# Last stage of an encoder layer: a new order of the expert chunks, the last two chunks in halves, the root's table and half of the centring placed elsewhere

**Trace summary.** How to read it: one execution, slowest core, us unless ns; L and a number is a source line. 1 busy time by engine, 2 the same in 40 slices (tenths; PEclk the granted TensorE clock), 3 DMA queues, 4 the chain that set the end, 5 groups by cost and what they waited for, 6 DMA issues and landing times.

```text
span 946.5 us, 10194 instructions; the slowest of 8 cores (939.1 to 946.5 us)
## 1 busy us (share of the span) xinstructions
PE 672.7 (71%) x3460; PEld 326.8 (35%) x3460; DVE 310.8 (33%) x615; ACT 211.8 (22%) x421; POOL 199.5 (21%) x171
## 2 busy tenths in 40 slices
PE   0666669799999999997855953433725549998874
PEld 0221014555725553222312312433615326432321
DVE  3201001300322111002012478977889993000003
ACT  0730041210101101020002215899409203000000
POOL 4000000000000000000000034888213481554510
PEclk9985558768788887999976985777766869999997
DMA  8999999999999999999999999999999999999991
GB/s 239 333 334 341 336 335 328 341 334 333 291 313 337 340 336 342 321 337 343 342 322 342 341 331 332 336 342 329 323 343 337 336 327 337 336 331 328 332 301 31
DMA packets 46300, 305.09 MB, mean 322 GB/s; under 512 B 8692, under 2 KB 8692, under 8 KB 9230
## 3 DMA queue, kind: packets, MB, share of 16 engines
q1 hardware_dynamic: 25005, 181.17, 57.4%
q0 software_dynamic: 19712, 121.30, 38.4%
q10 hardware_dynamic: 1532, 1.97, 0.7%
HBM read 325.21 MB, written 0.52 MB: 344 GB/s over the span
## 4 chain that ended last, share of the span: by engine, by line
DMA 36%; PE 32%; DVE 13%; issue 12%; POOL 4%; ACT 1%; SPq 1%; DVEq 1%; ACTq 0%; POOLq 0%
DMA slot<-w_ada 18%; DMA gathered<-peer_v,index 7%; PE ps L1159 5%; PE ps L1236 5%; DMA slot<-w_in 5%; PE ps L1378 4%; DVE gathered L978 4%; PE ps L1330 4%; DMA gathered<-peer_u,expert 3%; PE ps L1520 3%; DMA slot<-w_out 3%; POOL gathered L506 3%; PE ps L1215 2%; PE ps L1507 2%; DVE junk L1004 1%
## 5 line engine op out<-in xcount | busy, mean ns | idle before, releaser
L506 POOL DMA_INDIRECT gathered<-peer_u,expert x64 | 111.7, 1746 | 620.6 <-DVEq L969 527.2
L1159 PE MATMUL ps<-slot,cond_pad 128*32 128x512 f32 x704 | 124.2, 826 | 77.1 <-DMA slot<-w_ada 77.1
L978 DVE SCALAR_TENSOR_TENSOR gathered<-gathered,u_twice 128x2048 f32<-128x2048 f32 x64 | 144.5, 2291 | 17.6 <-DMA gathered<-peer_u,expert 10.9
L1520 PE MATMUL ps<-gathered,w_slot 128*64 128x512 f32 x512 | 114.8, 601 | 16.3 <-DMA gathered<-peer_v,index 14.3
L514 POOL DMA_INDIRECT gathered<-peer_v,index x64 | 71.6, 1119 | 73.7 <-PE ps L1520 54.6
L1159 PEld LDWEIGHTS ps<-slot,cond_pad 128*32 128x32 f32 x704 | 22.0, 128 | 151.8 <-issue 151.1
L1520 PEld LDWEIGHTS ps<-gathered,w_slot 128*64 128x64 f32 x512 | 42.4, 138 | 87.7 <-issue 87.2
L654 ACT ACTIVATE hot<-iota,minus_id 128x128 f32<-128x128 f32 x176 | 53.2, 388 | 10.0 <-DVEq L1008 6.9
L1115 DVE TENSOR_TENSOR z<-ps,g_row 128x512 f32<-128x512 f32 x2 | 1.4, 682 | 132.7 <-PE ps L1520 132.7
L717 DVE TENSOR_TENSOR mods<-ps,mods 128x512 f32<-128x512 f32 x6 | 4.1, 691 | 122.6 <-PE ps L1159 121.9
L1236 PE MATMUL ps<-slot,y_t 128*64 128x512 f32 x128 | 33.3, 677 | 15.4 <-DMA slot<-w_out 8.5
(11 more groups left out here) (291 smaller groups left out, 751.1 us busy)
## 6 DMA issues: line engine op xcount, KB each, us to landing
slot<-w_ada SPq DMA_DIRECT2D x88, 1024.0 KB, 21.3
slot<-w_in SPq DMA_DIRECT2D x44, 1024.0 KB, 20.0
slot<-w_out SPq DMA_DIRECT2D x16, 1024.0 KB, 28.4
slot<-w_q SPq DMA_DIRECT2D x16, 1024.0 KB, 33.6
gathered<-w_ada POOLq DMA_DIRECT2D x8, 1024.0 KB, 19.3
xn<-x_nat SPq DMA_DIRECT2D x4, 1024.0 KB, 13.2
slot<-w_kt SPq DMA_DIRECT2D x4, 1024.0 KB, 18.9
sk_t<-subkeys ACTq DMA_DIRECT2D x1, 1024.0 KB, 12.1
```

What stands on the lines that cost most here:

```text
L506: pool.indirect_dma_start(gathered[s][:, :], None, pu_d[:, :], bass.IndirectOffsetOnAxis(ap=expert[:, j:j + 1], axis=0)).then_inc(gathered ...
L978: dve.scalar_tensor_tensor(gathered[s][:, :], gathered[s][:, :], 1.0, u2_twice[:, :], ALU.mult, ALU.mult, accum_out=dots[:, j:j + 1]).then ...
L1159: mm = pe.matmul(ps[32 * c:32 * c + 32, ADA_BANK, :], cond_pad[:, k, :], w[:, c, :], start=k == 0, stop=k == KD - 1)
L1520: mm = pe.matmul(outs[c], w_slot[:, chunk, :], gathered[s][:, c * CH:(c + 1) * CH], start=j == 0, stop=j == CHUNKS - 1)
```

**Timings so far.**

- median of 3 runs: 940.12 us (939.84 to 942.72)
- the profiled execution's own time: 947.99 us
- span of its slowest core (core 4): 946.5 us
- spans of cores 0 to 7: 941.2, 940.9, 944.3, 939.3, 946.5, 943.6, 939.1, 940.7 us
- PE, DVE, ACT, POOL busy on core 4: 71%, 33%, 22%, 21% of the span
- moved by DMA on core 4: 305.09 MB, 322 GB/s over the span

**Task.**

```python
qh = (ut @ wq).reshape(T, 8, 2, 128)
scores = jnp.einsum('thpd,hpnd->thpn', qh, subkeys)      # 2 x 128 keys per head
top_s, top_i = lax.top_k(scores, 16)
...                                                      # the 16 best of 16 x 16 pairs
expert = i1 * 128 + i2                                   # 8 heads x 16 experts per token
gate = softmax(best_s)
act = gelu(einsum('pd,phkd->phk', u, pu[expert]))
out = einsum('phk,phkd->pd', gate * act, pv[expert])     # <- the stage of this change
x = LN_2(alpha * x + gate2 * out)                        # <- and this
```

**Patch.** The chunk order: chunks 8 to 19 first, then 20 to 63 in bit-reversed order, then 0 to 7. The last two positions (chunks 6 and 7) are no longer done chunk by chunk: TensorE does quarters 0 and 2 of chunk 6, four unread matmuls, quarters 0 and 2 of chunk 7 (which finish `y0`), quarters 1 and 3 of chunk 6, quarters 1 and 3 of chunk 7 (which finish `y1`). ACT does a Square and a Sqrt on one column, unread, after it has copied `g2_row`. In the tail the first half of the columns is centred (line 1124 of before) between the addition of epsilon and the reciprocal. x lies in memory tile by tile, each tile 1 MB in one piece, where before each of the 128 rows of a tile lay 32 KB from the next.

```diff
+LAST_CHUNKS, G_SLOTS = 8, 12
+CHUNK_ORDER = (list(range(LAST_CHUNKS, LAST_CHUNKS + G_SLOTS)) + [c for c in CHUNK_ORDER if c >= LAST_CHUNKS + G_SLOTS]
+               + list(range(LAST_CHUNKS)))
...
-    x_nat = dram("x_nat", [P, NT, D])
+    x_nat = dram("x_nat", [NT, P, D])
...
-                sp.dma_start(xn[:, n, :], x_nat[:, n, :]).then_inc(x_in[n], 16)
+                sp.dma_start(xn[:, n, :], x_nat[n]).then_inc(x_in[n], 16)
...
             kept_row("g2r", row_kept["g2"], g2_row)
+            order.link(act.activation(acts[:, 0:1], g2_row[:, 0:1], ACT.Square))
+            order.link(act.activation(acts[:, 0:1], acts[:, 0:1], ACT.Sqrt))
             root(5, 1)
...
-            def root(n, width, rows=P):
+            def root(n, width, rows=P, meanwhile=None):
                 order.settle()
                 dve.tensor_scalar(rstd[0:rows, 0:width], mv[0:rows, 0:width, 1], LN_EPS, None, ALU.add
                                   ).then_inc(sqrt_asked, 1)
+                if meanwhile:
+                    meanwhile()
                 dve.wait_ge(sqrt_made, n)
...
-            folded_root(5, "fold_z2")
-            dve.wait_ge(ln_kept, 8)
-            for j in range(2):
+            def centre(j):
                 own = slice(j * CH, (j + 1) * CH)
                 order.link(dve.scalar_tensor_tensor(z2[:, own], z2[:, own], folded[:, 0:1], ln2w_row[:, own],
                                                     ALU.subtract, ALU.mult))
+
+            dve.wait_ge(ln_kept, 8)
+            folded_root(5, "fold_z2", lambda: centre(0))
+            for j in range(2):
+                own = slice(j * CH, (j + 1) * CH)
+                if j:
+                    centre(j)
...
+            def keep_busy(name, n):
+
+                unread = claim(name)
+                for _ in range(n):
+                    pe.matmul(unread, ident[:, :], hot[0][:, 0:LOOK, :].rearrange("p t n -> p (t n)"), start=True, stop=True)
...
+            def add_rows(chunk, columns):
+                s = GATHER[("v", chunk)] % G_SLOTS
+                for c in columns:
+                    mm = pe.matmul(outs[c], w_slot[:, chunk, :], gathered[s][:, c * CH:(c + 1) * CH],
+                                   start=chunk == CHUNK_ORDER[0], stop=chunk == CHUNK_ORDER[-1])
+                return mm
+
             for j, chunk in enumerate(CHUNK_ORDER):
...
-                for c in (0, 2, 1, 3):
...
+                if j < CHUNKS - 2:
+                    add_rows(chunk, (0, 2, 1, 3)).then_inc(summed, 1)
+                elif j == CHUNKS - 2:
+                    add_rows(chunk, (0, 2))
+                    keep_busy("fold_z2", HOLD)
                 if j == ROW_CHUNK:
                     spread_mod("g2r", "g2")
+            finish(add_rows(CHUNK_ORDER[-1], (0, 2)))
+            add_rows(CHUNK_ORDER[-2], (1, 3))
+            finish(add_rows(CHUNK_ORDER[-1], (1, 3)))
             fold_stats("fold_z2", 3)
```

More of the change, by code:

```diff
@@ L71 @@
 EARLY = 4
-BUSY = 8
+BUSY, HOLD = 8, 4
 G2_FIRST = 8
@@ L147 @@
 CHUNK_ORDER = [sum((n >> b & 1) << 5 - b for b in range(6)) for n in range(CHUNKS)]
+LAST_CHUNKS, G_SLOTS = 8, 12
+CHUNK_ORDER = (list(range(LAST_CHUNKS, LAST_CHUNKS + G_SLOTS)) + [c for c in CHUNK_ORDER if c >= LAST_CHUNKS + G_SLOTS]
+               + list(range(LAST_CHUNKS)))
 GATHERS += [("v", c) for c in CHUNK_ORDER]
 GATHER = {name: n for n, name in enumerate(GATHERS)}
-G_SLOTS = 12
 AT_RANK, AT_LOOK, AT_PLACE, AT_HOT, AT_INDEX = 31, 33, 41, 43, 52
@@ L717, in ada_row, with folded_root @@
                 dve.tensor_tensor(row, ps[:, ADA_BANK, :], row, ALU.add).then_inc(row_made, 1)
-            def folded_root(n, asked):
+            def folded_root(n, asked, meanwhile=None):
                 order.settle()
@@ L727, in folded_root @@
                                                     ALU.mult, ALU.add))
-                root(n, 1)
+                root(n, 1, meanwhile=meanwhile)
             def row_stats(z, n, rows=P):
@@ L1491, in _ @@
                 add_late_ada(k)
-            unread = claim("y1")
+            def keep_busy(name, n):
+                unread = claim(name)
+                for _ in range(n):
+                    pe.matmul(unread, ident[:, :], hot[0][:, 0:LOOK, :].rearrange("p t n -> p (t n)"), start=True, stop=True)
             pe.wait_ge(dotted, PICKS - 3)
-            for _ in range(BUSY):
-                pe.matmul(unread, ident[:, :], hot[0][:, 0:LOOK, :].rearrange("p t n -> p (t n)"), start=True, stop=True)
+            keep_busy("y1", BUSY)
             pe.wait_ge(wgt_split, 1)
             finish(pe.matmul(claim("wt")[:, 0:OWN], split[:, 2, :], pair[:, :], start=True, stop=True))
-            for _ in range(2):
-                pe.matmul(unread, ident[:, :], hot[0][:, 0:LOOK, :].rearrange("p t n -> p (t n)"), start=True, stop=True)
+            keep_busy("y1", 2)
             for g in range(OWN // GROUP):
@@ L1514, in _ @@
             outs = [claim(f"y{c}")[i * OWN:(i + 1) * OWN, :] for i in range(2) for c in range(2)]
+            def add_rows(chunk, columns):
[4 more added lines that the diff above has]
+                return mm
             for j, chunk in enumerate(CHUNK_ORDER):
                 n = GATHER[("v", chunk)]
-                s = n % G_SLOTS
-                pe.wait_ge(gathered_in[s], 16 * (n // G_SLOTS + 1))
-                for c in (0, 2, 1, 3):
[L1520 to L1525, removed]
+                pe.wait_ge(gathered_in[n % G_SLOTS], 16 * (n // G_SLOTS + 1))
+                if j < CHUNKS - 2:
[3 more added lines that the diff above has]
+                    keep_busy("fold_z2", HOLD)
                 if j == ROW_CHUNK:
                     spread_mod("g2r", "g2")
+            finish(add_rows(CHUNK_ORDER[-1], (0, 2)))
+            add_rows(CHUNK_ORDER[-2], (1, 3))
+            finish(add_rows(CHUNK_ORDER[-1], (1, 3)))
             fold_stats("fold_z2", 3)
@@ L1548 @@
     shared = {
-        "x_nat": x.reshape(NT, P, D).transpose(1, 0, 2),
+        "x_nat": x.reshape(NT, P, D),
         "c": np.asarray(c)[0].reshape(KD, P).T,
```

**Outcome.** Change in run time: -0.47%.

The changed kernel runs in 0.9953 of the time before (95% interval 0.9932 to 0.9975), so 0.2 to 0.7% faster: 2.4 to 6.4 us of 940. Two later measurements of the same two kernels gave 0.9969 (0.9949 to 0.9988) and 0.9977 (0.9958 to 0.9997). The forecast was 936.2 of 940.12, a ratio of 0.9958. The plain medians, 937.81 us after and 940.36 before, hold some disturbed executions, which the ratios leave out.

The account below looks back on a forecast made before the run. The prediction took the 16 DMA engines to bound the kernel almost to the end. Banks -2.3, root -1.6 and x 0 gave -3.9 us, 940.12 to 936.2; own range 934.7 to 937.4, overall range 933.0 to 940.2.

Parts of the forecast that it names:

- The bound and the last landing: DMA is full almost to the end, so reordering the same chunks leaves the last landing at 925.4 us on core 4.
- three microseconds behind the engines' last packet: End of the chunks: the last gather lands at 925.4 us on core 4, the DMA engines ending at about 922.4.
- a sign of being wrong: In the changed profile, a last landing moved by more than 1 us either way would show the prediction wrong.
- The middle: 44 chunks, 23.7 full: 76 us of DMA against 76 of TensorE; no idle DMA, bounds 0 to +3 us.
- the case of the dry queue: Rival: DMA runs dry in the middle, the last byte comes up to 3 us later, 939.2 us; chance 0.08.
- The root: Tail after the epsilon: table load gone, centring ahead of the reciprocal; last row operation at +2.9 instead of +4.55, -1.6 us.
- x: Front: x in one piece brings 0, bounds 0 to -2.1 us; rival that it pays, 934.1 us, chance 0.08.
- The banks: Last landing to aggregation: 6.9 us instead of 9.2 on a core like 0, -2.3 us, bounds 1.8 to 3.2.
- let chunk 6 land 3.2 us ahead of chunk 7: Last two chunks: assumed landing spacing, from 1.049 MB at 330 GB/s; y0 then ready 2.3 us after the last landing.
- the unread matmuls are themselves late: Ahead of the last chunk: four take 3.54 us; without them y0 would be ready at +1.1, so they cost 1.2.
- the second case: Rival: the gain at the banks is eaten and only the root's is left, 938.1 us; chance 0.22.
- The case in which it falls and the change is slower: Rival: TensorE's clock falls while waiting for each of the last chunks; +3.7 us, 943.8 us; chance 0.08.

Follow-up runs that it names:

- e1: The kernel before with only x's memory layout changed, each tile of 128 rows in one piece of 1 MB; 0.9993 of before.
- e2: The kernel before with only the root's edits: its table loaded ahead and the first half centred ahead of the reciprocal; 0.9996 of before.
- e6_again: The changed kernel, unaltered, measured a second time; 0.9969 of before.
- e5: The kernel before with only the new chunk order, all chunks whole and no unread matmuls at the end; 0.9965 of before.
- e7: The changed kernel with chunk 6 done whole and without the four unread matmuls, only the last chunk in two pairs; 0.9964 of before.
- e11: The changed kernel with chunk 6 whole and no unread matmuls at the end, measured a second time on another chip; 0.9942 of before.
- e4: The changed kernel without the four unread matmuls ahead of the last chunk, the last two chunks still in halves; 0.9955 of before.
- e9_hold8: The changed kernel with eight unread matmuls instead of four; a single time of 939.0 us.
- e10_after: The changed kernel, unaltered, measured a third time, beside the version with chunk 6 whole; 0.9977 of before.

**Why the prediction was right, and where it was not.**

**The bound and the last landing: right.** The argument was that DMA is full to the end, so an order of the same chunks can't bring the last byte forward. From 256 MB moved to the last landing it is 148.3 us in e1 and 148.2 in e2, with the old order, and 147.6 to 149.0 in the nine profiles with the new one (150.3 in the slower execution before). The landings that the prediction worked out, 925.4 on core 4 and 920.8 on core 0, stand in the records at 925.4 and 920.9. Only the "three microseconds behind the engines' last packet" is not so: the last packets of 8 KB end at 925.1 and 920.5, 0.3 to 0.4 us ahead of the landing. The engines thin out and do not stop at once: on core 0 their share is 0.26 in 916 to 920 and still 0.03 in the next 4 us. Counted from the span's start the last landing on core 0 did move, from 920.9 to 915.4, which the prediction had named as a sign of being wrong; but with the old order it stands at 917.3 in e1 and 914.6 in e2, so executions differ that much by themselves.

**The middle: right.** DMA stayed at 1.00; the case of the dry queue did not occur.

**The root: right, a little larger.** Forecast -1.6, measured -1.78, on every core of every kernel that has it. The reciprocal starts 0.98 us after the epsilon (forecast 1.0), and the next row operation 0.27 after it, where 0.35 was taken.

**x: right as far as seen.** No gain in e1, and x's pieces land as with the old layout.

**The banks: right in sign, and the size missed.** The step that failed is "let chunk 6 land 3.2 us ahead of chunk 7". That was the steady pace of the stage, 1.049 MB at 330 GB/s. The last two landings are 913.0 and 915.4 on core 0, and 2.4 to 2.5 us apart on nearly every core; this is below even the lower bound of 2.7 that the prediction drew from core 4. The trace of before already had it: its last two full chunks, positions 60 and 62, land 2.48 to 2.75 us apart on the eight cores. The spacing acts as the sum has it: on core 2 of e6_again the two land 3.15 us apart, and the aggregation stands at +7.39, 0.7 earlier than on the other seven. Of the +8.09 that was measured against the forecast +6.8 (2.26 + 4.57; the text rounds to 6.9), 0.75 come from this spacing. The other 0.5 is TensorE's sum: forecast 5.46 from the landing to y0, measured 918.94 - 912.97 = 5.97, namely 0.14 + 1.07 for the start and the first pair, 3.63 for the unread matmuls, 1.04 for the second pair and 0.09 to DVE's start. DVE's 4.57 us were as forecast. The other end was right for core 0, 9.2 us against 9.16 in the records, but core 0 is not typical: the mean of the three profiles with the old order is 8.88. So the banks brought 8.88 - 8.08 = 0.8 us and not 2.3. What lay behind that was named in the prediction, that the unread matmuls are themselves late, and sized at 1.2 us; they cost 2.2.

**The sum.** By rows the change brings 1.78 + 0.8 = 2.6 us, and the forecast was 3.9. That would be 937.5 of the 940.12, between the forecast and the 938.1 of the second case, in which the gain at the banks is eaten; it lies just outside the forecast's own range, whose stated ends, 934.7 and 937.4, are a little wider than its bounds give (934.9 and 937.0). The three timings say 0.47, 0.31 and 0.23%: 4.4, 2.9 and 2.2 us, with intervals from 0.3 to 6.4 us that all hold 2.6. That the first of them meets the forecast so closely is luck and no proof of its steps; whether its 1.8 us above the rows are more than its scatter stays open. The parts add up where they were measured apart: e2 and e5 show 1.78 and 2.99 us in the rows, and e7, which holds both, 4.8, beside 3.4 and 5.4 us in its two timings.

**The clock.** The case in which it falls and the change is slower did not occur: in after no core fell ahead of y0, in its two repetitions one core of sixteen. The guard was not what held it there: e5 and e7 have no unread matmuls at this place, and none of their 24 profiled cores (e5, e7, e11) fell. Where the work between the waits was cut to half a chunk, in e4, two cores of eight fell at the last chunk. Whole chunks are no safeguard: core 0 of e9_hold8 fell at 907.4 us, behind a wait of 2.34, and core 1 of e10_after at 905.8, behind one of 1.96; with the old order, core 4 of before, its core 7 and core 4 of e1_x fell behind waits of 2.17, 1.99 and 2.53. That the half chunk is what made two cores fall in e4 is thus likely, and not shown. The Trainium skill, page "TensorE: Matmul & The Clock Gate", section "HAM oscillation — how this bites in real kernels", describes a loop in which the matmuls of a round take less time than its wait for DMA, and which restarts at the lower clock in each round; the prediction took it for this loop. On core 0 of after the waits between the last chunks, 0.5 to 1.6 us, are shorter than the 1.72 us of work, and the granted clock is 1.00, so this trace neither bears out that section of the Trainium skill nor contradicts it.

**What to carry to other kernels.**

When DMA is full to the end, order the work so that the last bytes are those whose work keeps pace with them, and count the tail from the last landing: here the order alone gave 3.0 us by the rows, and a split of the last piece nothing, since the engine behind it was serial anyway. Don't fill a wait with dummy work before knowing how long it is: four dummies of 0.91 us in a wait of 2.45 us, nearly half of which (1.08) real work already took, cost 2.2 us on nearly every core to save 1.0 us on a few, while a whole chunk kept there filled most of it at no cost. The pace of the last transfers is not that of the stream; take it from two landings at the end, which the trace of before holds, and take the baseline as a mean over the cores.

**What the runs showed of the hardware.**

The last two gathers land 2.45 us apart, although each is 1.049 MB and the stream moves 334 GB/s, 3.1 us for one; why stays open. A gather that moves no row lands 0.15 to 0.20 us behind the one ahead of it. x's pieces land at one of two levels, the first about 6 us and the median 11.2 to 12.1 after the issue, or about 8 and 12.5 to 13.6, on either layout, and differ by core within one execution: in after 6.2/11.7/17.2 on core 0 and 8.0/13.6/19.1 on core 4 (first, median, last). And one execution can move its bytes 1% more slowly than another on all cores (336 against 339 GB/s), which is 10 us at the end of this kernel and nearly four times what the change brings by its rows; a single profile of each kernel would have told a wrong story by its span.
